# A two-layer decoder trunk on eight cores: order of the first loads, value buffers, cached keys' products, page sums, convolution units and pool mixer

## The diff under test

- The load queue takes the gains, the rotation matrix and the first chunk's x first; GpSimd starts the weight loads once the third quarter of x is there; the first square and norm wait for the memset of the ones alone.
- The past values have four staging buffers in place of two.
- Page sums are done one or two at a time, between the quarters of the next chunk's norm as well; own value copies are set between parts of the norm.
- 20 convolution units in place of 14 come before the first score step.
- The products of the gathered keys and the queries are made on GpSimd, one instruction for 8 x 128 columns; VectorE sums them. Before, VectorE made product and sum with an accumulating instruction for each 128 columns.
- All 16 channel tiles of the pool mixer are VectorE's; before, GpSimd had four of them.

```diff
-FIRST_CV = 14
+FIRST_CV = 20
...
-DECODE_AT += [(("query", h), 14 + 2 * h) for h in range(8)]
+DECODE_AT += [item for h in range(8) for item in ((("query", h), 14 + 2 * h), (("dots", h), 15 + 2 * h))]
...
-    pvst = [A.take([128, 512], BF16) for _ in range(2)]
+    pvst = [A.take([128, 512], BF16) for _ in range(2)] + pvst2
...
-    ORDER = [("cv", 0), ("cv", 1), ("cv", 2)]
+    ORDER = [("cv", u) for u in range(6)]
     for k in range(len(PIECES)):
         ORDER.append(("mx", 0, k))
-        if k % 7 == 6:
-            ORDER.append(("cv", 3 + k // 7))
-    ORDER += [("cv", u) for u in range(12, FIRST_CV)] + [("bt", 0, 0), ("bt", 0, 1)]
+        if k % 6 == 5:
+            ORDER.append(("cv", 6 + k // 6))
+    ORDER += [("cv", u) for u in range(17, FIRST_CV)] + [("bt", 0, 0), ("bt", 0, 1)]
...
# ScalarE
-            if v >= 2:
-                S.wait_ge(*v_out[v % 2].at(*VUNITS[v - 2]))
-            S.copy(pvst[v % 2][:, :], PS[4 + v % 2][:, :]).then_inc(*vst_s.up(*key))
+            if v >= 4:
+                S.wait_ge(*v_out[v % 4].at(*VUNITS[v - 4]))
+            S.copy(pvst[v % 4][:, :], PS[4 + v % 2][:, :]).then_inc(*vst_s.up(*key))
...
-        S.wait_ge(*const_v.at())
+        S.wait_ge(*const_v.at("ones"))
...
# VectorE
         V.memset(onesb[:, :], 1.0)
-        V.memset(eps_ap[:, :], 1e-6)
+        V.memset(eps_ap[:, :], 1e-6).then_inc(*const_v.up("ones"))
+        V.wait_ge(*gall_ld.at())
+        norm(0)
         V.wait_ge(*const_ld.at("all"))
...
-                if h in (2, 4, 6) and (c, h) > (0, 2):
-                    page_sums(2)
+                if c > 0:
+                    page_sums(1)
             sine(("k", c, 7))
-            norm(c + 1)
-            page_sums(6)
+            norm_root(c + 1)
+            for q4 in range(4):
+                norm_chunk(c + 1, range(q4 * 4, q4 * 4 + 4))
+                page_sums(1)
+            page_sums(2 if c > 0 else 0)
...
             for tt in ((0, 1), (2, 3, 4), (5, 6, 7, 8))[t]:
                 for half in range(2):
+                    if t < 2:
+                        norm_chunk(7 + t, range(done, min(NCH, done + 4 - t)))
+                        done = min(NCH, done + 4 - t)
                     own_value(tt, half)
...
-                for s in range(8):
-                    keys = pages[k % 8][0:96, s * 128:(s + 1) * 128]
-                    ins = V.scalar_tensor_tensor(keys, keys, SCALE, qb[0:96, q, :], ALU.mult, ALU.mult, accum_out=Ssm[0:96, k * 8 + s:k * 8 + s + 1])
-                ins.then_inc(*dot_v.up(h, q))
+        def sample_scores():
+            k = sums.pop(0)
+            V.wait_ge(*kq_g.at(k // NS, k % NS))
+            V.tensor_reduce(Ssm[0:96, k * 8:k * 8 + 8], pages[k % 8][0:96, :].rearrange("p (s d) -> p s d", s=8), AX.X, ALU.add).then_inc(*dot_v.up(k // NS, k % NS))
...
# GpSimd
+        def multiply(h):
+            G.wait_ge(*dq_s.at(h))
+            for q in range(NS):
+                k = h * NS + q
+                G.wait_ge(*kv_ld[k % 8].at(k))
+                keys = pages[k % 8][0:96, :].rearrange("p (s d) -> p s d", s=8)
+                G.tensor_tensor(keys, keys, qb[0:96, q, :].unsqueeze(1).broadcast_to([96, 8, 128]), ALU.mult).then_inc(*kq_g.up(h, q))
...
+        G.wait_ge(*x_ld[2].at(0))
         for h in range(8):
             G.dma_start(out=wK[:, h, :].rearrange("p (a b) -> p a b", a=NCH), in_=w_k[h]).then_inc(*wk_ld[h].up())
...
# the pool mixer's chunk on VectorE: 16 of them in place of 12; GpSimd's loop over POOL_G = [4, 5, 6, 7] is gone
-            ch = POOL_V[i]
+            ch = POOL_OC[i]
...
# the load queue
+        Y.dma_start(out=gall.ap(), in_=g_all.ap()).then_inc(*gall_ld.up())
+        Y.dma_start(out=prot.ap(), in_=c_prot.ap()).then_inc(*prot_ld.up())
         load_x(0)
+        Y.dma_start(out=cspast[:, :, :], in_=cs_past[0]).then_inc(*cs_ld.up(0))
```

More of the change, by code:

```diff
@@ L50 @@
 ROWS = [[(0, 118), (118, 116), (234, 115)], [(0, 118), (118, 116), (234, 115)], [(0, 116), (116, 114), (230, 113)]]
-FIRST_CV = 14
-DECODE_AT = [(("means",), 8), (("gates",), 9), (("rows",), 11)]
-DECODE_AT += [(("query", h), 14 + 2 * h) for h in range(8)]
+FIRST_CV = 20
+DECODE_AT = [(("means",), 9), (("gates",), 10), (("rows",), 11)]
+DECODE_AT += [item for h in range(8) for item in ((("query", h), 14 + 2 * h), (("dots", h), 15 + 2 * h))]
 DECODE_AT += [(("peak", 0), 31), (("peak", 1), 32), (("peak", 2), 33), (("den",), 35)]
@@ L185, in build_program @@
     hacc = A.take([128, 512], F32)
+    pvst2 = [A.take([128, 512], BF16) for _ in range(2)]
     A = Arena(R6, B6)
@@ L263, in build_program @@
     win = [A.take([128, LP], F32) for i in range(2)]
-    gext = [A.take([128, LP], F32) for i in range(2)]
-    A = Arena(R5, B5)
-    gwin = [A.take([128, LP], F32) for i in range(2)]
     const_ld, own_ld, att_ld, dec_ld, stp_ld = sig("const_ld", 16), sig("own_ld", 16), sig("att_ld", 16), sig("dec_ld", 16), sig("stp_ld", 16)
-    const_v, cs_ld = sig("const_v"), sig("cs_ld", 16)
+    const_v, cs_ld, gall_ld, prot_ld = sig("const_v"), sig("cs_ld", 16), sig("gall_ld", 16), sig("prot_ld", 16)
     x_ld = [sig(f"x_ld{i}", 16) for i in range(4)]
@@ L281, in build_program @@
     k_out = [sig(f"k_out{i}", 16) for i in range(2)]
-    v_out = [sig(f"v_out{i}", 16) for i in range(2)]
+    v_out = [sig(f"v_out{i}", 16) for i in range(4)]
     kf_out = [sig(f"kf_out{i}", 16) for i in range(2)]
@@ L297, in build_program @@
                                                          sig("ds_v"), sig("ph_mm"), sig("ig_v"))
-    so_mm, so_s, dg_v, dq_mm, dq_s, dot_v = sig("so_mm"), sig("so_s"), sig("dg_v"), sig("dq_mm"), sig("dq_s"), sig("dot_v")
+    so_mm, so_s, dg_v, dq_mm, dq_s, kq_g, dot_v = sig("so_mm"), sig("so_s"), sig("dg_v"), sig("dq_mm"), sig("dq_s"), sig("kq_g"), sig("dot_v")
     pk_mm, pk_v, px_s, dn_mm, dn_v = sig("pk_mm"), sig("pk_v"), sig("px_s"), sig("dn_mm"), sig("dn_v")
@@ L304, in build_program @@
     st_sq, st_mm, st_s, st_v, st_bc, rs_s, h_v = sig("st_sq"), sig("st_mm"), sig("st_s"), sig("st_v"), sig("st_bc"), sig("rs_s"), sig("h_v")
-    hs_v, ex2_s, pl_v, pl_g = sig("hs_v"), sig("ex2_s"), sig("pl_v"), sig("pl_g")
+    hs_v, ex2_s, pl_v = sig("hs_v"), sig("ex2_s"), sig("pl_v")
     p_out, y_out = sig("p_out", 16), sig("y_out", 16)
-    POOL_G = [4, 5, 6, 7]
-    POOL_V = [ch for ch in POOL_OC if ch not in POOL_G]
     UNITS = [("k", c, h) for c in range(9) for h in range(8)] + [("q", h, t) for h in range(8) for t in range(3)]
@@ L477, in sum_squares @@
                 PE.matmul(PS[6][:, 0:n], onesb[:, :], sq2[ch % 2][:, 0:n], start=(ch == 0), stop=(ch == NCH - 1)).then_inc(*nm_mm.up(c, ch))
-        PE.wait_ge(*const_v.at())
+        PE.wait_ge(*const_v.at("ones"))
         sum_squares(0, range(NCH))
+        PE.wait_ge(*prot_ld.at())
         for c in range(6):
@@ L699, in sample_turned @@
             PE.matmul(PS[5][:, 128:132], osm[:, :], ident[:, 0:128:32], start=True, stop=True).then_inc(*tn_mm.up(h))
+        PE.wait_ge(*const_v.at("ident"))
         gates()
@@ L815, in tensor_program @@
                 for ch in range(oc, oc + 4):
-                    PE.wait_ge(*(pl_g if ch in POOL_G else pl_v).at("dT", ch))
+                    PE.wait_ge(*pl_v.at("dT", ch))
             if k >= 2:
@@ L932, in scalar_program @@
             S.wait_ge(*v_out[v % 2].at("v", -1, 7, half))
+            S.wait_ge(*v_out[2 + half].at("v", 5, 3, half))
             S.wait_ge(*vf_out[v % 2].at("v", -1, 8, half))
@@ L980, in scalar_program @@
                 if h > 0:
-                    S.wait_ge(*dot_v.at(h - 1, 3))
-                S.copy(qb[:, :, :].rearrange("p a b -> p (a b)"), PS[5][:, :]).then_inc(*dq_s.up(h))
+                    S.wait_ge(*kq_g.at(h - 1, 3))
+                S.activation(qb[:, :, :].rearrange("p a b -> p (a b)"), PS[5][:, :], AF.Copy, scale=SCALE).then_inc(*dq_s.up(h))
             elif item == ("peak", 2):
@@ L1031, in scalar_program, with small_ends, pool_squares @@
         S.wait_ge(*hs_v.at("hsm"))
-        def small_end(ch):
-            if ch in POOL_G:
-                i = POOL_G.index(ch)
+        def small_ends(chs):
+            for ch in chs:
+                i = POOL_OC.index(ch)
                 if i >= 2:
[L1037 to L1054, removed]
+                    S.wait_ge(*pl_v.at("dT", POOL_OC[i - 2]))
+                S.copy(ext[i % 2][:, NPH + NOWN:LP], hsm[:, ch, :]).then_inc(*ex2_s.up(ch))
+        def pool_squares(ks):
+            for k in ks:
+                residual_squares("pool", POOL_OC[k], k, T4, ("pool", POOL_OC[k]))
+        small_ends((12, 13, 14, 15, 8, 9, 10, 11, 4, 5))
+        pool_squares(range(4))
+        small_ends((6, 7, 0, 1))
+        pool_squares(range(4, 8))
+        small_ends((2, 3))
+        pool_squares(range(8, 16))
         spread("pool", T4)
@@ L1086, in norm, with norm_root @@
         def norm(c):
+            norm_root(c)
+            norm_chunk(c, range(NCH))
+        def norm_root(c):
             n = CHUNKS[c][1]
-            xp = xp512 if c < 6 else xp349
```

(77 more changed lines are left out.)

## The program it belongs to

```python
def trunk(x, pos, past_kv, conv_hist, pool_hist, ...):          # D_MODEL 2048, DEPTH 2, D_FF 5632
    for layer in range(DEPTH):
        h = rmsnorm(x, norm_mix[layer])
        if layer % 2 == 0:      # q, k, v, gate_b, gate_c, x_conv = split(h @ w_in)
            mix, k, v, conv_state = even_mixer(...)   # rope; block-sparse attention: own block of 256 keys and the top 3
                                # by q . mean(k); u = gate_c * x_conv; conv of 3 taps; concat([attn, gate_b * conv]) @ w_o
        else:
            mix, pool_state = odd_mixer(...)          # windows 2, 4, 8, 16: (mean over the window - h) @ w_pool[g] * scale
        x = x + mix
        x = x + swiglu(rmsnorm(x, norm_ffn[layer]), w_gate[layer], w_up[layer], w_down[layer])
    return rmsnorm(x, norm_final), new_k, new_v, new_conv, new_pool
```

## Baseline

| what | us |
|---|---|
| median of 3 runs (lowest, highest) | 3919.11 (3913.47, 4319.06) |
| the profiled execution's own time | 3907.03 |
| its span, slowest core (all: 3856.3 to 3906.0) | 3906.0 |
| TensorE, VectorE, ScalarE, GpSimd busy | 3406.2, 1551.8, 762.7, 483.7 |
| first key unit on TensorE starts at | 90.65 |
| TensorE's waits for the copies of the core's own values | 23.4 |
| pool mixer, from 2744 to 2941: span, TensorE busy, VectorE busy | 197, 72.3, 164.4 |

### One profiled run, no edit

How to read it: one execution, slowest core, us unless ns; L and a number is a source line. 1 busy time by engine, 2 the same in 40 slices (tenths; PEclk the granted TensorE clock), 3 DMA queues, 4 the chain that set the end, 5 groups by cost and what they waited for, 6 DMA issues and landing times.

```text
span 3906.0 us, 62741 instructions; the slowest of 8 cores (3856.3 to 3906.0 us)
## 1 busy us (share of the span) xinstructions
PE 3406.2 (87%) x22908; PEld 2126.2 (54%) x22908; DVE 1551.8 (40%) x3369; ACT 762.7 (20%) x1706; POOL 483.7 (12%) x600
## 2 busy tenths in 40 slices
PE   1998878868778989999999999999259999999995
PEld 0343334435555666765666666666126666666663
DVE  1666665576677655223121211212781211212114
ACT  1222222103344544511000000002020000000011
POOL 1111211120111010000010000000710000000000
PEclk9999889989889999999999999999679999999997
DMA  8656565841233222163444444444114444544445
GB/s 167 182 173 198 155 186 169 200 126 44 71 103 77 66 71 61 44 140 56 71 78 74 69 81 68 81 75 67 19 22 71 72 80 70 83 76 71 79 69 113
DMA packets 148601, 368.93 MB, mean 94 GB/s; under 512 B 19554, under 2 KB 69446, under 8 KB 144082
## 3 DMA queue, kind: packets, MB, share of 16 engines
q0 software_dynamic: 79168, 266.37, 35.4%
q1 hardware_dynamic: 69138, 98.55, 8.6%
HBM read 505.05 MB, written 33.88 MB: 138 GB/s over the span
## 4 chain that ended last, share of the span: by engine, by line
PE 76%; DVE 12%; DMA 5%; issue 3%; ACT 1%; SPq 1%; another core or an unknown queue 0%; DVEq 0%; POOL 0%; ACTq 0%; POOLq 0%
PE ps L431 34%; PE ps L804 16%; PE ps L546 4%; PE ps L447 4%; PE ps L617 3%; PE ps L591 3%; PE ps L567 3%; PE ps L595 3%; DMA R<-cache_k,R 2%; PE ps L470 2%; DVE R L1568 2%; DVE R L1502 1%; DVE R L1097 1%; DVE R L1407 1%; DMA v_scr<-R 1%
## 5 line engine op out<-in xcount | busy, mean ns | idle before, releaser
L431 PE MATMUL ps<-R,RW 128*128 128x349 bf16 (+1 forms) x9024 | 1335.8, 311 | 1.2 <-ACT R L955 1.2
L431 PEld LDWEIGHTS ps<-R,RW 128*128 128x128 bf16 x9024 | 881.6, 98 | 451.1 <-issue 3.6
L804 PE MATMUL ps<-R,RW 128*128 128x349 bf16 (+1 forms) x4224 | 629.2, 311 | 0.0
L1522 DVE TENSOR_TENSOR R<-ps,R 128x349 bf16<-128x349 f32 (+1 forms) x264 | 137.0, 520 | 1091.1 <-PE ps L431 1083.7
L804 PEld LDWEIGHTS ps<-R,RW 128*128 128x128 bf16 x4224 | 410.9, 98 | 211.5 <-issue 4.4
L1488 DVE TENSOR_TENSOR R<-ps,R 128x349 f32<-128x349 f32 (+1 forms) x432 | 224.5, 520 | 529.3 <-PE ps L804 433.7
L1020 ACT ACTIVATE R<-ps 128x349 f32<-128x349 f32 (+1 forms) x264 | 121.5, 460 | 1592.7 <-PE ps L431 1144.5
L969 ACT ACTIVATE R<-ps 128x349 bf16<-128x349 f32 (+4 forms) x712 | 319.0, 456 | 301.3 <-PE ps L595 227.5
L1321 DVE TENSOR_REDUCE R<-ps 128x2 f32<-128x512 f32 (+2 forms) x496 | 321.8, 677 | 90.7 <-PE ps L567 70.7
L567 PE MATMUL ps<-R 128*128 128x512 bf16 (+3 forms) x528 | 205.2, 394 | 97.6 <-DVE R L1321 71.1
L617 PEld LDWEIGHTS ps<-R 128*116 128x116 bf16 (+4 forms) x2080 | 215.9, 136 | 89.6 <-issue 40.8
(11 more groups left out here) (204 smaller groups left out, 2496.7 us busy)
## 6 DMA issues: line engine op xcount, KB each, us to landing
RW<-w_gate POOLq DMA_DIRECT2D x88, 512.0 KB
RW<-w_up POOLq DMA_DIRECT2D x88, 512.0 KB
RW<-w_down POOLq DMA_DIRECT2D x128, 352.0 KB
R<-x_past SPq DMA_DIRECT2D x24, 1024.0 KB, 8.1
R<-x_own SPq DMA_DIRECT2D x24, 698.0 KB, 16.1
RW<-w_cv POOLq DMA_DIRECT2D x24, 512.0 KB
v_scr<-R SPq DMA_DIRECT2D x64, 128.0 KB
R<-kt_scr SPq DMA_DIRECT2D x8, 1024.0 KB, 5.7
```

Of the source, the lines that this page charges most:

```text
L431: ins = PE.matmul(PS[b][:, 0:n], WB[i % 4][:, ch, :], rhs(ch, c0, n), start=(ch == 0), stop=(ch == nch - 1))
L804: ins = PE.matmul(PS[SETS[oc % 2][t]][:, 0:n], WB[i % 4][:, ch, :], aT[:, ch, c0:c0 + n], start=(ch == 0), stop=(ch == PER - 1))
```

## On the chip

The kernel now needs 2.7% less time.

The ratio of the time after to the time before is 0.9728, 95% interval [0.9676, 0.9781]: by the median of 3919.11 us that is 107 us less, about 3812 us. The profiled execution took 3798.99 us, its slowest core spans 3797.9 us. (Plain medians, 3920.78 after and 3919.78 before, hold runs in which one or both dies ran at a lower clock; the ratio leaves these out.)

The account below looks back on a forecast made before the run. TensorE, busy 3406 of 3906 us, bounds the kernel, so only holes can be filled: 52 + 28 + 18 + 42 + 10 = 150 us, of which 140 kept from 3919, giving 3779 us, between 3725 and 3835.

Parts of the forecast that it names:

- five holes that were named: TensorE's waits: first square 74.1 us, rotations for ScalarE 45.7, own value copies 23.4, block maxima 71.1, mixer's first product 60.5.
- Start: Wait for the first square, 74.1 us: with x first, its 4.2 MB take 25 us; 52 us off.
- the weights still arrive before their units: At the kernel's start: weights held back behind x still come in time for the units using them; within the 52 us.
- Past chunks: Rotations wait 45.7 us for ScalarE; four buffers end most, single page sums shorten VectorE's stops: 28 us off.
- Own chunks: The 23.4 us of waits for value copies mostly go: 18 us off.
- Attention: Block maxima waits, 71.1 us: six more convolution units and products moved off VectorE (56.3 us) take 42 us off.
- Mixer: Pool mixer's first waits shrink by about 24 and 9 us; GpSimd's four channels cost VectorE 24: 10 us net.
- The strongest way to the other side: Page transfers, late x and GpSimd slowing VectorE leave about 3833 us, 3845 at worst; within 2% 0.08, slower 0.02.

## Review

### Why the prediction was right, and which of its terms were too large

The forecast was 3779 us, 140 us less than before, in a range of 3725 to 3835; measured were about 3812 us by the ratio, 107 us less (ratio 0.9728 [0.9676, 0.9781]). The direction, the range and the account held: TensorE's busy time is the same to 0.5 us (3406.2 and 3405.7 us), and each of the five holes that were named became smaller. The main cause is the earlier start: it puts the first key unit at 27.9 us where it was at 90.3, and 40 us of that are left when the second chunk's norm begins. Added alone to the kernel before, it gave 38 us of the slowest core's time (3878.87 and 3881.29 us against 3913.8 to 3927.0) and 30 us by the mean of the eight cores. Next come attention (31 us), the past chunks (20), the own chunks and queries (11) and the mixer (10).

- *Start, 52 us forecast, 40 measured.* The step that failed is "the weights still arrive before their units"; the forecast had no wait for transfers behind the first norm. The first key unit came 62 us sooner, better than forecast, but the DMA engines were then full (share 0.90 to 1.02, 202 to 238 GB/s) up to 95 us: the first key took 24.48 us to reach memory, the two key buffers stopped VectorE and TensorE with it, and the value weights came 4.4 us late; the first chunk took 22 us longer. With four key buffers nothing was won, TensorE then waited 15.9 us for value weights; with 3.1 MB of them left out the second norm began 7 us sooner, and the key stores' wait stayed. So the transfers hold this chunk in two ways, and taking away one of them gave back 7 of the 22 us at most. In the kernel before, the second x stood in front of the key stores in the same queue too, and VectorE had no wait for them; from 90 to 144 us, while they were stored, the share of the DMA engines was 0.58 there. Whether another order in that queue would free the stores was not tried. The new start seems to need the page sums out of the first chunk too: added alone, with them in, it reached the second norm 14 us later, with one page sum waiting 18.0 us; the page sums were not moved by themselves.
- *Past chunks, 28 forecast, 20 measured.* The forecast: four value buffers end ScalarE's waits for stores, and page sums one at a time shorten VectorE's stops. ScalarE's wait for stores was the right cause: with two value buffers in the new kernel the stretch of five chunks took 370.7 us instead of 340.0, and the kernel about 25 us more. The forecast took page sums one at a time for a gain of their own. They are one only beside four buffers (340.0 against 352.5 us in batches); with two buffers the new kernel was 11 us slower here than the kernel before (370.7 against 359.8). Why they hurt there was not isolated; VectorE's waits for pages were shorter (11.9 against 42.5 us), those for ScalarE longer (54.2 against 29.5). The term was too large because TensorE's waits for VectorE in these chunks grew from 11.0 to 33.6 us, while 40.6 us of waits for ScalarE went.
- *Own chunks, 18 forecast, 11 measured.* The wait for value copies fell from 23.4 to 6.9 us as said, and on the two slowest cores TensorE's waits in this stretch fell from 61.0 to 43.7 us and the stretch by 16.5; by the mean of eight cores it is 11 us. This part wasn't run alone.
- *Attention, 42 forecast, 31 measured.* The forecast: moving the products of the gathered keys and the queries to GpSimd, and six more convolution units ahead, shorten TensorE's waits for block maxima. With the products back on VectorE attention took 22 to 24 us more, so they carry most of it. GpSimd kept up: a product took 2.44 us, estimated at 3.1. The term was too large in what it took the relief to be worth: the sums that stay on VectorE cost 37.9 us where product and sum had cost 56.3 and 19.5 (accumulator reads), and on each core one VectorE instruction was held for 10 us by GpSimd (below). The forecast gave most of the waits for maxima (71.1 us) as won, and 51.5 are left.
- *Mixer, 10 forecast, 10 measured.* The forecast: with GpSimd's four channels gone VectorE's additions get faster, and the four channels cost VectorE most of that again. An addition took 1.96 to 2.62 us beside GpSimd and 1.33 without it, the wait ahead of the first product from 60.5 to 36.4 us, the 24 us that were forecast. The additions give 13.5 us of it (34.8 us to 21.3 for the first four channels); the rest is VectorE's other operations there. The second wait fell from 35.2 to 24.7 us, and the four channels that VectorE took over brought a fourth: 21.1 and 15.7 us stand where one of 15.6 stood.

The additions of the mixer in the timeline of the kernel after, four in 5.33 us where four took 7.95 before:

```profile
2653.39 5.33 DVE L1582 TENSOR_TENSOR R<-R 128x1057 f32<-128x1057 f32 x4 [0.17 <-DVE R L1574]
```

The strongest way to the other side, late transfers and contention taking most of the gain, was partly real: late transfers took 22 us in the first chunk, GpSimd held VectorE in attention, and with the smaller terms 33 us of the 140 were lost. How much of attention's 11 us is due to the holding was not isolated.

### What to carry to other kernels

When a start is moved forward, count the bytes that are wanted up to the next stage against the rate of full queues; the lead that is kept is what the transfers allow, and small stores that hold a double buffer may land behind bulk loads. Two changes to one stage (more buffers, finer interleaving) may be worth less than nothing apart and much together, so test the corners. For work taken off an engine, subtract what stays on it and what the other engine's traffic adds to its remaining instructions. And read the single instructions behind a mean: a mean of eight can be one long one.

### What the runs showed of the hardware

A run of GpSimd products can hold a VectorE instruction for its whole length; VectorE's maxima over PSUM go on beside it. Groups of VectorE in attention with the products on GpSimd (900 to 1180 us of the kernel after), then GpSimd's own:

```profile
L1333 DVE TENSOR_REDUCE R<-ps 128x2 f32<-128x512 f32 (+2 forms) x162 | 104.4, 674 | 22.9 <-PE ps L564 21.5 <-PE ps L566 0.9
L1416 DVE TENSOR_REDUCE R<-R 96x8 f32<-96x1024 f32 x32 | 37.9, 1204 | 0.0
L1407 DVE TENSOR_TENSOR R<-ident,QsT 128x512 f32<-128x512 f32 x8 | 14.9, 1862 | 12.8 <-ACT R L981 12.8
...
L1650 POOL TENSOR_TENSOR R<-R 96x1024 f32<-96x1024 f32 x32 | 77.3, 2441 | 55.6 <-ACT R L981 55.6
```

And two of them in the kernel before (1000 to 1280 us):

```profile
L1321 DVE TENSOR_REDUCE R<-ps 128x2 f32<-128x512 f32 (+2 forms) x165 | 107.4, 676 | 24.4 <-PE ps L567 15.0 <-remote 7.7 <-PE ps L569 0.8
...
L1395 DVE TENSOR_TENSOR R<-ident,QsT 128x512 f32<-128x512 f32 x8 | 5.4, 680 | 0.0
```

The mean of the product of two tiles in SBUF went from 680 to 1862 ns, but no single one took that long: seven of the eight took 0.69 us and one took 10.05. The two cases in the timeline of core 3, VectorE's product and GpSimd's four, first the common one:

```profile
1009.78 0.69 DVE L1407 TENSOR_TENSOR R<-ident,QsT 128x512 f32<-128x512 f32 x1 [3.82 <-ACT R L981]
1009.83 9.77 POOL L1650 TENSOR_TENSOR R<-R 96x1024 f32<-96x1024 f32 x4 [0.67 <-ACT R L981]
```

```profile
1031.47 10.05 DVE L1407 TENSOR_TENSOR R<-ident,QsT 128x512 f32<-128x512 f32 x1
1031.70 9.26 POOL L1650 TENSOR_TENSOR R<-R 96x1024 f32<-96x1024 f32 x4
```

Where VectorE's product came first, GpSimd's first product took 2.86 us and the others 2.34. In the other case VectorE's product ended 0.56 us after GpSimd's fourth. Each of the eight cores has one such hold, of 10.05 to 10.17 us. Two small instructions of core 3 were held as well, until a run of products ended: a product of 128x144 took 1.63 us (else 0.31), and a copy of 128x2, with one input in SBUF, 2.02 us (else 0.17). The maxima over PSUM stayed at 676 and 674 ns; none of the 56 that ran beside a GpSimd product took over 0.70 us, and none of VectorE's sums over one SBUF tile, seven of them beside one, over 1.21. The Trainium skill, page "SBUF — State Buffer", section "Who interferes with whom", has it that a VectorE instruction with two SBUF inputs contends with a GpSimd instruction that reads SBUF, and that one with at most one doesn't, outside VectorE's two-port modes; the held products, the sums and the mixer's additions (1.96 to 2.62 and 1.33 us) agree, and no run here shows in which mode the copy ran.

The early key stores share their engines with loads issued elsewhere: 128 KB took 24.48 us beside full queues. The Trainium skill, page "DMA: Bandwidth & Descriptors", section "Issuing engines are not separate DMA queues", says that transfers started by different engines run on the same 16 DMA engines and interleave; the trace agrees: from 0 to 105 us the packets of the load queue took 39.4% of the time of the 16 engines and those of GpSimd's queue 53.3%.

The two dies differed in attention by some 35 us within one execution, in either kernel: 808.3 us on the mean of cores 4 to 7 and 842.9 on 0 to 3 after, 841.4 and 871.6 before, and in the run with batched page sums it was the other way round (844.1 and 810.1). In the last third of it (1250 to 1530 us, after) the granted clock was 0.98 to 0.99 on the slower die and 1.00 on the other. A change of 20 us in this stretch is seen only between like dies.
